# Attention scores in two tiles of 384 keys, and one expert's weights loaded into the arena

**Profile.** One profiled execution on the slowest core, in us unless ns is written; L12 is line 12 of the kernel. 1 busy time (PEld: TensorE's weight loads), 2 busy tenths in 40 slices (PEclk: granted clock), 3 DMA queues, 4 the chain that ended last, 5 costly groups with the idle time before them and its releaser, 6 DMA issues.

```text
span 1605.7 us, 16374 instructions
## 1 busy us (share of the span) xinstructions
PE 1400.2 (87%) x6439; PEld 779.0 (49%) x6439; DVE 443.4 (28%) x795; ACT 329.9 (21%) x673; POOL 170.0 (11%) x268
## 2 busy tenths in 40 slices
PE   2899999888688877878788749999999999999998
PEld 0445456644454444444444324445445476874443
DVE  1200226714411111111111160213442265332211
ACT  2110005502000000000000031143445512110211
POOL 0000000020411111111111110001111032100000
PEclk9999999999689999999999959999999999999999
DMA  8765220003399999999999661111111101003100
GB/s 353 313 256 214 100 84 21 1 10 131 94 373 427 426 426 426 426 427 425 425 427 427 278 268 52 53 53 53 53 53 53 52 1 53 1 1 113 45 13 39
DMA packets 30996, 298.85 MB, mean 186 GB/s; under 512 B 8813, under 2 KB 9509, under 8 KB 13158
## 3 DMA queue, kind: packets, MB, share of 16 engines
q1 hardware_dynamic: 19296, 274.74, 41.9%
q0 software_dynamic: 6304, 12.68, 2.1%
q10 hardware_dynamic: 5350, 10.81, 1.8%
HBM read 294.45 MB, written 13.18 MB: 192 GB/s over the span
## 4 chain that ended last, share of the span: by engine, by line
PE 65%; DMA 23%; DVE 6%; ACT 3%; issue 2%; POOL 1%; POOLq 0%; SPq 0%; DVEq 0%; ACTq 0%
DMA ring<-in_w_up 20%; PE ps L1324 13%; PE ps L1246 8%; PE ps L1224 4%; PE ps L1588 3%; PE ps L1329 3%; PE ps L1134 3%; PE ps L1100 3%; PE ps L1423 3%; PE ps L1374 2%; PE ps L1560 2%; PE ps L1078 2%; PE ps L1156 2%; DMA ring<-in_w_ada 1%; PE ps L1041 1%
## 5 line engine op out<-in xcount | busy, mean ns | idle before, releaser
L1246 PE MATMUL ps<-ring,arena 128*64 128x256 f32 x2048 | 253.4, 410 | 58.4 <-DMA ring<-in_w_up 57.5
L1246 PEld LDWEIGHTS ps<-ring,arena 128*64 128x64 f32 x2048 | 163.5, 148 | 161.0 <-issue 104.2
L1324 PE MATMUL ps<-arena,ring 128*128 128x512 f32 x512 | 225.8, 598 | 1.6 <-ACT arena L880 1.6
L1324 PEld LDWEIGHTS ps<-arena,ring 128*128 128x128 f32 x512 | 98.3, 192 | 125.7 <-issue 123.8
L1258 PE MATMUL ps<-ring,arena 128*64 128x512 f32 x512 | 119.9, 609 | 25.2 <-issue 25.2
L841 ACT ACTIVATE arena<-ps 128x256 f32<-128x256 f32 x32 | 12.3, 384 | 443.2 <-PE ps L1246 443.2
L1258 PEld LDWEIGHTS ps<-ring,arena 128*64 128x64 f32 x512 | 41.1, 139 | 83.3 <-issue 83.3
L1829 DVE TENSOR_TENSOR arena<-arena,ps 128x256 f32<-128x256 f32 x32 | 13.5, 422 | 221.8 <-ACT arena L845 221.8
L597 POOL DMA_INDIRECT experts_results<-arena x34 | 34.7, 1021 | 378.1 <-DVE arena L1840 377.5
L1224 PE MATMUL ps<-ring,arena 128*128 128x512 f32 x128 | 57.9, 614 | 0.8 <-DVE arena L1708 0.8
L1423 PE MATMUL ps<-arena,ring 128*128 128x512 f32 x128 | 57.4, 592 | 0.0
(11 more groups left out here) (349 smaller groups left out, 1784.5 us busy)
## 6 DMA issues: line engine op xcount, KB each, us to landing
ring<-in_w_gate SPq DMA_DIRECT2D x32, 2048.0 KB, 20.8
ring<-in_w_up SPq DMA_DIRECT2D x32, 2048.0 KB, 22.4
ring<-in_w_down SPq DMA_DIRECT2D x32, 2048.0 KB, 22.2
ring<-in_w_in SPq DMA_DIRECT2D x16, 2048.0 KB, 7.9
ring<-in_w_ada SPq DMA_DIRECT2D x12, 2048.0 KB, 15.6
ring<-in_w_out SPq DMA_DIRECT2D x4, 2048.0 KB, 8.3
arena<-experts_results POOLq DMA_DIRECT2D x4, 1024.0 KB, 7.9
arena<-in_x ACTq DMA_DIRECT2D x2, 1024.0 KB, 23.2
```

The costliest lines, as they stand in the source:

```text
L1246: mm = pe.matmul(ps[64 * c:64 * c + 64, b, 0:256], xeT[:, u, k % 4, 64 * (k // 4):64 * (k // 4) + 64], w[:, k, 256 * c:256 * c + 256], sta ...
L1324: mm = pe.matmul(bank(b), w[:, k, c * P:(c + 1) * P], h3T[:, k, :], start=k == 0, stop=k == KD - 1)
```

**Timings so far.**

| | before |
|---|---|
| time, median of 3 runs | 1609.13 us |
| the profiled execution's own time | 1607.44 us |
| its span | 1605.7 us |
| TensorE busy | 1400.2 us, 87% |
| VectorE, ScalarE, GpSimd busy | 28%, 21%, 11% |
| bytes moved by DMA | 298.85 MB, mean 186 GB/s |

**Computes.**

```python
def block(qi):
    s = jnp.einsum('bqhmd,bkhmd->bhmqk', qi, k, preferred_element_type=jnp.float32) * scale
    p = jax.nn.softmax(s, axis=-1)
    a = p[:, :, 0] - lam * p[:, :, 1]
    return jnp.einsum('bhqk,bkhv->bqhv', a.astype(v.dtype), v)
o = rms_norm(o, g_subln) * (1.0 - lambda_init)
...
xb = h_pad[tok]
y = (jax.nn.silu(xb @ w_gate[e]) * (xb @ w_up[e])) @ w_down[e]
```

**Modification.** The score matmuls: keys and queries lie in both halves of the partitions (`kd`, `qd`; 384 keys in each half, the queries twice), and one matmul of 64 rows by 384 keys works on partitions 0 to 63, the other on 64 to 127, into two PSUM banks. The rotary embedding writes four tiles for each head where it wrote two or one, the copy of the context's keys two where it wrote one, and no zeros are written. The output of odd heads goes to bank 7 in place of 6, and a head's norm is done one to two tiles later, its squares in two parts.

The experts: the weights of expert 15 (`KEPT`) are loaded into 12,288 words of the arena (`keep_w`), once the router's logits are there, on the queue that fills the ring. The ring carries the other 31, and the halves swap after expert 15. Some tiles of the routing move to other places in the arena; `g_final` is loaded as a broadcast DMA after the last expert's weights have been issued, and `gt2s` is copied during the output projection.

```diff
-B_SECOND = B_MOE + 3 * NEXP
+KEPT = 15
+B_SECOND = B_MOE + 3 * (NEXP - 1)
 SECOND = ["q", "k", "v", "gate_s", "gk", "gv", "gq", "gate_g", "ms0", "w_branch_sb_2", "ms1", "mg0", "w_branch_gdn_2", "mg1"]
 RING2 = 4
 
...
         fcs = at(6144, NT, H, 2 * P)
-        qz = at(4096, H, 2, S)
-        kT = at(8192, H, NKEY)
+        qd = at(4096, H, 2, S)
+        kd = at(8192, H, 2, NKEY // 2)
         hT = at(11264, KD, S)
...
-        rt = at(21320, 2700)
+        keep_w = at(9472, 3, BLK)
+        gfb = at(17664, D)
+        gt2s = at(25488, 512)
+        wr = at(26000, KD, 36)
+        rbias = at(26288, 36)
+        rt = at(21760, 2704)
         gffb = at(10240, D)
         rowt = at(8192, 2, D)
-        rcon = at(24064, 8, NEXP)
-        tabs = at(24320, 3, ROUNDS * NEXP).bitcast(I32)
+        rcon = at(24464, 8, NEXP)
+        tabs = at(24720, 3, ROUNDS * NEXP).bitcast(I32)
 
         def rv(word, *shape):
             n = math.prod(shape)
...
+
+            act.wait_ge(sem("o_mm"), NT * (h + 1))
+            for q in blocks:
+                act_link(act, nc.scalar.activation(oh[:, 0:P], ps[:, 6 + h % 2, q * P:(q + 1) * P], ACT.Square,
+                                                   scale=rz[:, h, q, 0:1], accum_out=oss[:, h % 2, q:q + 1]))
+
         def act_subln(act, h):
 
-            act.wait_ge(sem("o_mm"), NT * (h + 1))
-            for q in range(NT):
-                act_link(act, nc.scalar.activation(oh[:, 0:P], ps[:, 6, q * P:(q + 1) * P], ACT.Square,
-                                     scale=rz[:, h, q, 0:1], accum_out=oss[:, q:q + 1]))
-            act_link(act, nc.scalar.activation(oln, oss, ACT.Ln, scale=1.0 / P, bias=eps))
-            nc.scalar.activation(orstd, oln, ACT.Exp, scale=-0.5).then_inc(sem("rms"), 1)
+            act_link(act, nc.scalar.activation(oln[:, h % 2, :], oss[:, h % 2, :], ACT.Ln, scale=1.0 / P, bias=eps))
+            nc.scalar.activation(orstd[:, h % 2, :], oln[:, h % 2, :], ACT.Exp, scale=-0.5).then_inc(sem("rms"), 1)
 
         @block_.sync
         def _(sp):
...
-            with sp.Fori(0, NEXP // 2) as i:
+            def load_expert(e, free, slots):
+
+                for w, src in enumerate(expert_weights(e)):
+                    sp.wait_ge(sem("blocks_used"), free + w)
+                    dst = ring[:, slots + w, :].rearrange("p (k n) -> p k n", k=src.shape[1])
+                    sp.dma_start(dst, src).then_inc(sem(f"block_in_{slots + w}"), 16)
+
+            for e in range(2):
+                load_expert(e, B_MOE - RING + 1 + 3 * e, 3 * e)
+            sp.wait_ge(sem("tensor_step"), TENSOR_STEP["logits"] + 1)
+            sp.wait_ge(sem("gt2s"), 2)
+            for w, src in enumerate(expert_weights(KEPT)):
+                sp.dma_start(keep_w[:, w, :].rearrange("p (k n) -> p k n", k=src.shape[1]), src).then_inc(sem("kept_in"), 16)
+            with sp.Fori(1, KEPT // 2) as i:
                 for u in range(2):
-                    for w, src in enumerate(expert_weights(2 * i + u)):
-                        s_ = 3 * u + w
-                        sp.wait_ge(sem("blocks_used"), 6 * i + (B_MOE - RING + 1 + s_))
-                        dst = ring[:, s_, :].rearrange("p (k n) -> p k n", k=src.shape[1])
-                        sp.dma_start(dst, src).then_inc(sem(f"block_in_{s_}"), 16)
+                    load_expert(2 * i + u, 6 * i + (B_MOE - RING + 1 + 3 * u), 3 * u)
+            load_expert(KEPT - 1, B_MOE - RING + 1 + 3 * (KEPT - 1), 0)
+            with sp.Fori(NEXP // 4, NEXP // 2) as i:
+                for u in range(2):
+                    load_expert(2 * i + u, 6 * i + (B_MOE - RING - 2 + 3 * u), 3 - 3 * u)
+            sp.wait_ge(sem("kept_used"), 3)
+            sp.dma_start(gfb, a["g_final"].rearrange("(o n) -> o n", o=1).to_broadcast([P, D])).then_inc(sem("gfb_in"), 16)
 
             sp.wait_ge(sem("vector_step"), VECTOR_STEP["flag"] + 1)
             more = sp.value_load(flag[0:1, 0:1], min_val=0, max_val=1)
...
 
-                sp.wait_ge(sem("blocks_used"), B_SECOND + m - (RING if m < RING2 else RING2) + 1)
+                last = B_SECOND - RING + (m - B_SECOND) % RING if m < RING2 else B_SECOND + m - RING2
+                sp.wait_ge(sem("blocks_used"), last + 1)
...
 
-            pool.wait_ge(sem("mixf_mm"), H)
-            for m in range(2):
-                o = HD * (1 - m)
-                nc.gpsimd.memset(qz[o:o + HD, :, m, :], 0.0).then_inc(sem("cleared"), 1)
-
-            pool.wait_ge(sem("cleared"), CLEARED["qz"])
             pool.wait_ge(sem("mod_rows"), 2)
-            pool.wait_ge(sem("rotary_q"), 2 * H + H)
+            pool.wait_ge(sem("rotary_q"), 8 * H)
             for n in range(2):
                 nc.gpsimd.partition_broadcast(gt1b[:, n * 512:n * 512 + 512], modr[32 * n:32 * n + 1, 1, :], P).then_inc(sem("broadcast"), 1)
                 pool.wait_ge(sem("broadcast"), n + 2)
...
                         act.wait_ge(sem("kc_mm"), n - H + 1)
                     else:
                         act.wait_ge(sem("blocks_used"), B_K + 1)
-                    nc.scalar.copy(kT[:, n - H, 0:CTX], bank(4 + n % 2, CTX)).then_inc(sem("kc"), 1)
+                    for m in range(2):
+                        nc.scalar.copy(kd[0:HD, n - H, m, 0:CTX], ps[HD * m:HD * m + HD, 4 + n % 2, 0:CTX]).then_inc(sem("kc"), 1)
...
                         act.wait_ge(sem("score_max"), 2 * i + m + 1)
                         if i >= 2:
                             act.wait_ge(sem("pr_turned"), i - 1)
-                        nc.scalar.activation(ex[:, i % 2, m, :], banks(2 * m, NKEY), ACT.Exp, bias=nmax[:, m:m + 1],
+                        nc.scalar.activation(ex[:, i % 2, m, :].rearrange("p (z n) -> p z n", z=2), ps[:, 2 * m:2 * m + 2, 0:NKEY // 2], ACT.Exp, bias=nmax[:, m:m + 1],
                                              accum_out=zsum[:, 2 * (i % 2) + m:2 * (i % 2) + m + 1]).then_inc(sem("exps"), 1)
-                    if q == 2 and h >= 1:
-                        act_subln(act, h - 1)
                     if i >= 2:
                         act_prT(act, i - 2)
+                    if q == 2 and h >= 1:
+                        act_squares(act, h - 1, (0, 1))
+                    if q == 3 and h >= 1:
+                        act_squares(act, h - 1, (2, 3))
+                        act_subln(act, h - 1)
             act_prT(act, H * NT - 2)
             act_prT(act, H * NT - 1)
+            act_squares(act, H - 1, range(NT))
             act_subln(act, H - 1)
 
             act.wait_ge(sem("mixa"), H)
             act.dma_start(rowt[0:1, 0, :], a["g_ffn_norm"]).then_inc(sem("rows_in"), 16)
-            act.dma_start(rowt[0:1, 1, :], a["g_final"].rearrange("(o n) -> o n", o=1)).then_inc(sem("rows_in"), 16)
             act.dma_start(wr[:, :, 0:NGRP], a["w_router_group"][0].rearrange("(k p) n -> p k n", p=P)).then_inc(sem("rows_in"), 16)
             act.dma_start(wr[:, :, NGRP:36], a["w_router_expert"][0].rearrange("(k p) n -> p k n", p=P)).then_inc(sem("rows_in"), 16)
             act.dma_start(rbias[0:1, 0:NGRP], a["b_router_group"]).then_inc(sem("rows_in"), 16)
...
-            pe.wait_ge(sem("rotary_q"), 3 * H)
-            pe.wait_ge(sem("cleared"), CLEARED["qz"])
-            pe.wait_ge(sem("kc"), H)
+            pe.wait_ge(sem("rotary_q"), 8 * H)
+            pe.wait_ge(sem("kc"), 2 * H)
 
             def scores(i):
                 h, q = divmod(i, NT)
                 for m in range(2):
                     if i >= 1:
                         pe.wait_ge(sem("exps"), 2 * (i - 1) + m + 1)
-                    lq = qz[:, h, m, q * P:(q + 1) * P]
-                    pe.matmul(bank(2 * m), lq, kT[:, h, 0:512], start=True, stop=True)
-                    pe.matmul(bank(2 * m + 1, NKEY - 512), lq, kT[:, h, 512:NKEY], start=True, stop=True).then_inc(sem("scores"), 1)
+                    for z in range(2):
+                        o = slice(HD * z, HD * z + HD)
+                        pe.matmul(bank(2 * m + z, NKEY // 2), qd[o, h, m, q * P:(q + 1) * P], kd[o, h, m, :], start=True, stop=True)\
+                            .then_inc(sem(f"scores_{z}"), 1)
 
             def weigh(i):
                 h, q = divmod(i, NT)
...
+                if q == 0 and h >= 2:
+                    pe.wait_ge(sem("mixa"), h - 1)
                 for k in range(KT):
-                    mm = pe.matmul(ps[:, 6, q * P:(q + 1) * P], prT[:, k, :], v[:, k, h * P:(h + 1) * P],
+                    mm = pe.matmul(ps[:, 6 + h % 2, q * P:(q + 1) * P], prT[:, k, :], v[:, k, h * P:(h + 1) * P],
                                    start=k == 0, stop=k == KT - 1)
                 mm.then_inc(sem("o_mm"), 1)
 
             def turn_o(h):
-                if h >= 1:
-                    pe.wait_ge(sem("mixa"), h)
+                pe.wait_ge(sem("o_normed"), NT * (h + 1))
                 for q in range(NT):
-                    pe.wait_ge(sem("o_normed"), NT * h + q + 1)
-                    mm = pe.transpose(ps[:, 7, q * P:(q + 1) * P], oz(q), IDENT)
```

(178 more changed lines are left out.)

16 lines of the change are left out of this document (4 added, 12 removed).

**Outcome.** New time over old: 0.9843, so faster.

The changed kernel takes 1583.03 us (median of 4 runs, 1579.89 to 1586.37) against 1609.11 us before: 26.1 us less, a ratio of 0.9843 with a 95% interval of 0.9826 to 0.9860. The profiled execution took 1583.82 us, its span is 1582.1 us, 23.6 us less than the profiled one of before; the runs of the changed kernel lie up to 6.5 us apart, so the traces account for 23.6 and not for 26.1.

A forecast was written before the change was run, and what follows sets the result against it. The prediction took the DMA to bound the experts and TensorE to bound attention, with VectorE limiting after the change. From 1609.1 us it took 13.5 for the kept expert and 8 for attention: 1587.6 us, range 1580 to 1597.

The forecast's parts named there:

- the expert stage is bound by the DMA: Experts: the DMA engines were taken to be busy all the time at 419 GB/s.
- the three blocks are worth 15.0 us less 1.5: Experts: one expert's three 2 MB blocks, loaded during the router's chain, save 15.0 us less 1.5, giving 13.5 us.
- The 1.5 us for delayed gathers: Start of the experts: estimated loss because the first gathers of token rows queue behind the kept expert's weights.
- TensorE bounds attention: Attention: one query tile follows the other after 4.65 us on TensorE, of which the scores take 2.58.
- two 64-row matmuls share it: Attention scores: two 64-row matmuls run side by side, cutting scores to about 1.3 us and TensorE to about 3.4.
- VectorE would then set a pace of 4.1 us: Attention: with shorter scores, VectorE's maxima, combination, small operations and head norms limit a tile at about 4.1 us.
- a tile gains 0.55: Attention: each query tile gets 0.55 us shorter, 9 us over 16 tiles.
- the shorter stalls between heads give 2 us: Attention, between heads: shorter stalls gain 2 us more, on top of the tiles' 9 us.
- the rotary's extra writes and the last head's tail give back 3 us: Attention: VectorE's extra rotary writes and the last head's remaining tail cost 3 us of the gain.
- The attention term of 8 us: Attention as a whole: 9 us from tiles and 2 from stalls, less 3 given back, make 8 us.
- I had given 11: Attention, gains before losses: 9 us from 16 tiles and 2 us from shorter stalls between heads.

**Why the prediction was right on the whole, and where it was not.**

The forecast was 1587.6 us, in a range of 1580 to 1597; the kernel takes 1583.0. The main cause of the gain is that 6.29 MB of weights, one expert of 32, travel while the DMA would have idled, instead of in the stage that the DMA limits. With that part alone the kernel took 1593.7 us against 1607.7 before, 14.0 us less; with everything changed but the same loads put back among the ring's, where the DMA is busy, it took 1595.7 instead of 1583.0. The second cause is the shorter attention: alone 1598.1 us, 9.6 us less.

**That the expert stage is bound by the DMA, and that the three blocks are worth 15.0 us less 1.5.** Right. With the kept expert alone (expert 15's weights loaded into the arena, attention as before) the stage from the router's logits to ScalarE's step for the last expert's gate shrank by 12.9 us and the kernel by 14.0. In the whole change that stage is 12.2 us shorter than before, but 14.1 shorter than with the attention part alone: a changed attention by itself lengthens it by 0.9 to 1.9 us, which the forecast hadn't and whose cause is open. The 1.5 us for delayed gathers was mis-sized: the first expert's gate came 25.6 us after the logits instead of 25.4 with the kept expert alone, and 26.3 instead of 25.9 with the changed attention. The first gather was issued about 15 us after the kept expert's loads, and the last of them landed 2 to 3 us later, so there was little left to queue behind.

**That TensorE bounds attention and that two 64-row matmuls share it.** Right in kind, mis-sized. The scores of a tile fell from 2.58 to 1.60 us and not to 1.3. The two halves work side by side, but not perfectly: 1.60 us for the same columns is 1.6 times the old rate. The Trainium skill, TensorE: Matmul & The Clock Gate, Part 3, gives the length of row tiles that run together as that of one matmul plus 4 ns for each further tile. By that rule, worked out as an estimate from the old rate for four pairs, it would be 1.31 us here; the trace agrees with the overlap and not with its size.

**That VectorE would then set a pace of 4.1 us, so that a tile gains 0.55.** This step failed. The chain in the middle of a head is TensorE alone (1.60 + 0.81 + 1.34 = 3.75 us), so a tile gains 0.9 us there. I had spread VectorE's norm of a head over all tiles; it falls in one place, and VectorE is in the chain only around it, for 6.6 us of a head. The mean comes out close to the forecast all the same: a head with a norm in it takes 16.5 us, 4.1 a tile, but TensorE sets more than half of it, and before it was 20.9 us, 5.2 a tile with its stall, and not 4.65. Nor do all 16 tiles gain. The first four take 18.2 us after 18.3, and the tail behind the last scores 17.9 after 18.4; the twelve tiles between take 45.1 us after 58.3, 1.1 us less for each.

**That the shorter stalls between heads give 2 us.** Mis-sized. With the norm's later place alone the output projection starts 5.0 us earlier, though only 2.4 of them reach the kernel's time. Of the 13.8 us that the stretch from the first score to the projection lost, 5.2 come with the later norm alone and 7.1 with the row tiles alone. This order of work is no side matter: the row tiles alone bring the projection 3.8 us forward and the kernel 2.1, with it (the attention part alone) they bring 9.4 and 9.6. Part of that is the clock: with the norm at its old place TensorE waits 2.3 us for ScalarE at each head's end, and behind one of these waits its granted clock was 0.50 and twelve matmuls took 2.70 us instead of 1.34.

**That the rotary's extra writes and the last head's tail give back 3 us.** Right for the writes, which cost 2.3 us in every trace with row tiles, and near for the tail, which stayed but for 0.5 us. What I had not counted is the clock: after the longer wait TensorE's granted clock stands at 0.50 until 256 us, so the first tiles run at half speed, where before it was at 0.98 and more from 240 us on. In two other kernels with row tiles it was back about 13 us after the first score instead of 16, and the same tiles took 17.1 us instead of 18.2.

**What the forecast had not.** Between the projection and the logits 1.0 us is lost in all five kernels whose attention was changed, where 16 matmuls take 8.64 us instead of 6.95 at a clock of 0.80. TensorE's granted clock also differed in two stretches that the change doesn't touch, 1.9 us against it before 80 us and 2.7 us for it in the second block. Both vary between kernels that do the same there: before 80 us the changed kernel with its kept blocks loaded late had the 0.94 of the kernel before, and behind the last gate the other six kernels have 694.1 to 695.7 us where the changed one has 692.5. I count them as chance; no run shows what sets them.

The attention term of 8 us came close, but by misses that cancel, and that is luck. In the profiled executions the logits came 8.7 us earlier. From the first score to the projection 13.8 us were gained where I had given 11. Against them I had set 3 us, and 5.2 were lost: 2.3 by the rotary's writes, 1.0 between projection and logits, and 1.9 by the clock ahead of the Fourier mix, with which the change has nothing to do.

**What to carry to other kernels.**

Where a stage is bound by loads, look for idle DMA time ahead of it and for memory that is free by then. Here the time of the bytes moved into that hole came off the end nearly one for one (14.0 of 15.0 us), though they were used in the middle of the stage, and the same bytes moved later than it were worth nothing here. Where a faster step sits in a pipeline, sum up each engine's work tile by tile and not as a mean: what decides is where a lump falls. Here moving the lump gained 2.4 us alone, the faster step 2.1 alone, and both together 9.6 us. Count what the new layout costs the engine that writes it, and what TensorE's clock does after it has waited for that.

**What the runs showed of the hardware.**

- Row tiles of 64 by 384 in float32, two to a map in two PSUM banks, ran 1.6 times as fast as the full-height matmuls over the same columns (1.60 against 2.58 us), and not twice.
- A VectorE write of 64 partitions cost as much as one of 128: four of 64x512 took 2.85 us (0.71 each), where one of 128x512 took 0.69.
- When TensorE began the scores after 5.0 us without work, its granted clock was 0.50 (1.2 GHz) from 240 to 256 us; in the kernel before, which began them after 2.7 us, it was 0.59 from 236 to 240 and 0.98 and more from then on.
- Equal waits weren't followed by equal clocks: in the kernel with the row tiles alone TensorE waited 2.3 us at two heads' ends. After the first the granted clock was 0.50 and twelve matmuls took 2.70 us, after the second it was 1.00 and they took 1.44.
- Gathers of token rows issued 15 us after a load of 6.29 MB, whose last block was in flight for 3 us more, lost little: the first expert's gate came 0.2 us later after the logits with the kept expert alone than before, and 0.4 us later in the changed kernel than with the attention part alone.
